# Norms in the projection's stage, bias tables as inputs, an eleventh slot, and a new plan of the expert units in a hybrid decoder step

### What is the reference?

```
xn   = rmsnorm(x, norm1)
proj = xn @ w_in                      # conv q/k/v of group A, z, b, a | nsa q, kv, win, gates of group B
A    = gated_delta(conv(proj), state)                     # 4 heads, 128 x 128 states
q    = rmsnorm(q, q_norm) * 64**-0.5 ; k = rmsnorm(k, k_norm[stream])   # per head of 64 columns
B    = gates * (compressed + selected + window attention of q, k, v, with bias rel_tab[bucket(dist)])
h    = x + concat(A, B) @ w_o
xn   = rmsnorm(h, norm2)
s    = (xn @ peer_wq) . sub_keys ; top 16 of 128 x 128 keys for each of 8 heads -> eid, gate
y    = h + sum over 128 picks of gate * gelu(xn . u[eid]) * v[eid]
```

### What was edited?

- The norms of queries and keys move into project_stage. For each tile ScalarE makes 14 squares of 64 columns with their sums, VectorE a scale, ScalarE one square root, VectorE a reciprocal and 14 scalings in place. They stand between the jobs of the following tiles. The columns of the queries are laid out on the host in the order that the transposes want.
- The three bias tables are made on the host and are inputs. keys_stage loads them with three DMAs, and nobody waits for them there. Its squares, sums, gains, the table and the turning round are gone.
- The stores of key and value rows (17 DMAs) move to delta_stage. The 4 MB copy of win_sample becomes the last DMA of keys_stage, and is waited for only at the kernel's end. The gates' way through DRAM stays, and is waited for in the sample stage.
- In attend 0 VectorE no longer starts with the page rows (they need the page table's DMA). They are made at its end.
- norm2's gain is loaded as one row of 4 KB in each route, and TensorE spreads it into PSUM with two matmuls against a row of ones.
- SLOTS is 11 instead of 10, so AHEAD is 6. The mixed activations are split in two buffers to make room.
- PLAN: units in (attend 1, route 1, attend 2, route 2, attend 3, route 3, sample, route 4) go from (30, 68, 46, 68, 58, 68, 110, 34) to (26, 58, 42, 62, 50, 64, 144, 36).

```diff
@@ project_stage, scalar
+            def squares(m):
+                r = ROWS[m]
+                act.wait_ge(out_a, 2 * (m + 1))
+                act.wait_ge(out_v, 2 * (m + 1))
...
+                for i, g in enumerate(g for lo, hi in GAINS for g in range(lo, hi)):
+                    c = C_NQ + g * HD
+                    last = act.activation(places[m][0:r, i * HD:(i + 1) * HD], S.h_tok[0:r, m, c:c + HD], ACT.Square,
+                                          accum_out=rs[0:r, m, g:g + 1])
+                last.then_inc(hsq_ok, 1)
+            def root(m):
+                act.wait_ge(hms_ok, m + 1)
+                act.activation(rs[0:ROWS[m], m, :], rs[0:ROWS[m], m, :], ACT.Sqrt).then_inc(hroot_ok, 1)
...
+                if 5 <= j < 4 * TILES + 4 and j % 4 == 1:
+                    squares(j // 4 - 1)
+                if 5 <= j < 4 * TILES + 4 and j % 4 == 3:
+                    root(j // 4 - 1)
@@ project_stage, vector
+                if 8 <= j <= 4 * TILES + 4 and j % 4 == 0:
+                    norm_heads(j // 4 - 2)
@@ keys_stage, sync
+            sp.dma_start(S.bias[:, :, :].rearrange("p h k -> p (h k)"), I["bias_p"]).then_inc(S.bias_in, 16)
+            sp.dma_start(S.bias_s[:, :], I["bias_s"]).then_inc(S.bias_in, 16)
+            sp.dma_start(S.bias_w[:, :], I["bias_w"]).then_inc(S.bias_in, 16)
             sp.wait_ge(gate_ok, 1)
...
+            sp.dma_start(O["win_sample"][0, :, 0:WIN - DEC_SEQ], I["state_win_kv"][0, :, DEC_SEQ:WIN])\
+                .then_inc(S.rows_out, 16)
@@ attend_prompt_stage, vector
+            step(dve.memset(lc[:, :, :], 0.0))
             if m == 0:
-                dve.wait_ge(table_in, 16)
...
+                dve.wait_ge(S.bias_in, 16 * 3)
@@
-SLOTS, D_SLOTS = 10, 5
+SLOTS, D_SLOTS = 11, 5
@@
-PLAN = [("attend", 0, 0), ("route", 0, 20), ("attend", 1, 50), ("route", 1, 118), ("attend", 2, 164), ("route", 2, 232),
-        ("attend", 3, 290), ("route", 3, 358), ("sample", 4, 468), ("route", 4, 502)]
+PLAN = [("attend", 0, 0), ("route", 0, 20), ("attend", 1, 46), ("route", 1, 104), ("attend", 2, 146), ("route", 2, 208),
+        ("attend", 3, 258), ("route", 3, 322), ("sample", 4, 466), ("route", 4, 502)]
@@ route_stage, tensor
+            pe.wait_ge(gain_in, 16)
+            pe.wait_ge(one_ok, 1)
+            for part in range(2):
+                mm = pe.matmul(pq[part][0:r, :], row_one[:, 0:r], gain[:, part * 512:part * 512 + 512],
+                               start=True, stop=True)
```

More of the change, by code:

```diff
@@ L115, in project_stage @@
         xs = a.sb("xs", [P, 2, D_MODEL])
+        places = [spare[:, D_MODEL * (i + 1):D_MODEL * (i + 1) + 14 * HD] for i in range(2)]
+        places = [places[m % 2] for m in range(TILES - 1)] + [
+            xs[:, :, :].rearrange("p a b -> p (a b)")[:, 2 * TOK:2 * TOK + 14 * HD]]
         sqs = xs[:, :, :].rearrange("p a b -> p (a b)")[:, 0:2 * TOK].rearrange("p (a t) -> p a t", a=2)
@@ L265, in taps, with norm_heads @@
                 ins.then_inc(taps_ok, 1)
+            def norm_heads(m):
+                r = ROWS[m]
+                dve.wait_ge(hroot_ok, m + 1)
+                dve.reciprocal(rs[0:r, m, :], rs[0:r, m, :]).then_inc(hinv_ok, 1)
+                dve.wait_ge(hinv_ok, m + 1)
+                for i, (lo, hi) in enumerate(GAINS):
+                    for g in range(lo, hi):
+                        h = S.h_tok[0:r, m, C_NQ + g * HD:C_NQ + (g + 1) * HD]
+                        dve.scalar_tensor_tensor(out=h, in0=h, scalar=rs[0:r, m, g:g + 1],
+                                                 in1=S.gq[0:r, :] if i == 0 else S.gk[0:r, i - 1, :],
+                                                 op0=ALU.mult, op1=ALU.mult)
+            dve.memset(rs[:, :, :], 1.0).then_inc(rs_ok, 1)
             normalise(0)
+            dve.wait_ge(S.gains_in, 32)
+            dve.tensor_scalar(S.gq[:, :], S.gq[:, :], SCALE, None, ALU.mult).then_inc(gq_ok, 1)
+            dve.wait_ge(gq_ok, 1)
             for j, (kind, m, c) in enumerate(jobs):
@@ L540, in _ @@
             sp.dma_start(s0[:, :, :, :], I["state_gdn"][0].rearrange("b h k v -> k b h v")).then_inc(s0_in, 16)
+            for m in range(TILES - 1):
+                rows = slice(m * P, (m + 1) * P)
+                sp.dma_start(O["kv_rows_prompt"][0, 0, rows].rearrange("t s g d -> t (s g d)"),
+                             S.h_tok[:, m, C_KV:C_WIN]).then_inc(stored, 16)
+                sp.dma_start(O["win_prompt"][0, 0, rows].rearrange("t s g d -> t (s g d)"),
+                             S.h_tok[:, m, C_WIN:C_G]).then_inc(stored, 16)
+            sp.dma_start(O["kv_rows_sample"][0].rearrange("b t s g d -> (b t) (s g d)"),
+                         S.h_tok[0:NSAMP, TILES - 1, C_KV:C_WIN]).then_inc(stored, 16)
+            for b in range(DEC_BATCH):
+                sp.dma_start(O["win_sample"][0, b, WIN - DEC_SEQ:WIN].rearrange("t s g d -> t (s g d)"),
+                             S.h_tok[b * DEC_SEQ:(b + 1) * DEC_SEQ, TILES - 1, C_WIN:C_G]).then_inc(stored, 16)
             sp.wait_ge(st_ok, NP * GH)
@@ L1021, in _ @@
-            for m in range(TILES - 1):
-                sp.wait_ge(hn_ok, m + 1)
-                rows = slice(m * P, (m + 1) * P)
-                sp.dma_start(O["kv_rows_prompt"][0, 0, rows].rearrange("t s g d -> t (s g d)"),
-                             S.h_tok[:, m, C_KV:C_WIN]).then_inc(stored, 16)
-                sp.dma_start(O["win_prompt"][0, 0, rows].rearrange("t s g d -> t (s g d)"),
-                             S.h_tok[:, m, C_WIN:C_G]).then_inc(stored, 16)
-            sp.wait_ge(hn_ok, TILES)
@@ L1109, in _ @@
             vrep = pv[:, :].rearrange("p (g d) -> p g d", g=GROUPS)
-            for g in range(GROUPS):
-                for j in range(PH):
-                    h = g * PH + j
-                    last = dve.tensor_scalar(S.vbd[:, h, :], vrep[:, g, :], S.head_rows[:, h:h + 1], None, ALU.mult)
+            for h in range(NH):
+                last = dve.tensor_scalar(S.vbd[:, h, :], vrep[:, h // PH, :], S.head_rows[:, h:h + 1], None, ALU.mult)
             step(last)
@@ L1146, in _ @@
                 act.activation(S.qT[:, :, m * P:m * P + r], pT[m % 2][:, :, 0:r], ACT.Copy).then_inc(qT_ok, 1)
-            for h in range(0, NH, 2):
-                act.wait_ge(back_mm, h + 1)
-                act.activation(S.bias[:, h, :], pb[0][:, :], ACT.Copy).then_inc(back_a, 1)
         @block.gpsimd
         def _(pool):
+            pool.memset(S.gates[:, :, :], 0.0).then_inc(gz_ok, 1)
             pool.memset(S.qbd[:, :, :, :, :], 0.0).then_inc(qbd_ok, 1)
-            pool.memset(S.gates[:, :, :], 0.0).then_inc(qbd_ok, 1)
-            pool.memset(turn[:, :], 0.0).then_inc(turn_ok, 1)
-            pool.wait_ge(turn_ok, 1)
-            pool.affine_select(out=turn[:, :], in_=turn[:, :], compare_op=ALU.not_equal, fill=1.0,
-                               base=1 - P, pattern=[[1, P]], channel_multiplier=1).then_inc(turn_ok, 1)
-            pool.wait_ge(gain_ok, 1)
-            pool.wait_ge(sq_ok, TILES)
-            for m in range(TILES):
-                r = ROWS[m]
-                h = S.h_tok[0:r, m, C_NQ:C_NQ + W].rearrange("p (g d) -> p g d", d=HD)
-                pool.tensor_tensor(h, h, gain[0:r, :, :], ALU.mult).then_inc(hg_ok, 1)
-            pool.wait_ge(hn_ok, TILES)
             for i, c in enumerate((C_KV + 3 * P, C_WIN + P)):
@@ L1191, in _ @@
             mm.then_inc(cmp_mm, 1)
-            pe.wait_ge(turn_ok, 2)
-            pe.wait_ge(back_in, 16)
-            for h in range(NH):
-                if h >= 2:
-                    pe.wait_ge(back_v if h % 2 else back_a, h // 2)
-                pe.matmul(pb[h % 2][:, :], turn[:, :], back[:, h, :], start=True, stop=True).then_inc(back_mm, 1)
 def load_windows(sp, I, win, win_in, bb, b):
@@ L1383, in _ @@
             dve.tensor_tensor(oc[:, 0, :, :], oc[:, 0, :, :], occ[:, :, :], ALU.add).then_inc(o_ok, 1)
+            if m == 0:
+                dve.wait_ge(table_in, 16)
+                dve.wait_ge(row_ok, 1)
+                step(dve.tensor_copy(rowf[:, :], row[:, :]))
+                step(dve.tensor_scalar(S.page_row[:, :], table[:, :], float(P), rowf[:, 0:1], ALU.mult, ALU.add))
             ex.dve(dve, n1)
@@ L1940, in _ @@
         def _(sp):
+            sp.dma_start(gain, I["norm2"]).then_inc(gain_in, 16)
             if m >= 2:
@@ L2023, in _ @@
             step(dve.reciprocal(rstd[0:r, :], rt[0:r, :]))
-            if m == 0:
-                dve.wait_ge(ex.gain_in, 16)
-            dve.scalar_tensor_tensor(out=xn, in0=hres, scalar=rstd[0:r, 0:1], in1=ex.gain[0:r, :],
-                                     op0=ALU.mult, op1=ALU.mult).then_inc(xn_ok, 1)
+            dve.wait_ge(gain_mm, 1)
+            for part in range(2):
+                c = slice(part * 512, part * 512 + 512)
+                last = dve.scalar_tensor_tensor(out=xn[:, c], in0=hres[:, c], scalar=rstd[0:r, 0:1],
+                                                in1=pq[part][0:r, :], op0=ALU.mult, op1=ALU.mult)
```

(1 more changed line is left out.)

235 lines of the change are left out of this document (87 added, 148 removed).

### What did one profiled run look like?

How to read it: one execution, slowest core, us unless ns; L and a number is a source line. 1 busy time by engine, 2 the same in 40 slices (tenths; PEclk the granted TensorE clock), 3 DMA queues, 4 the chain that set the end, 5 groups by cost and what they waited for, 6 DMA issues and landing times. The chain is left out here.

```text
span 2296.2 us, 19158 instructions
## 1 busy us (share of the span) xinstructions
PE 1612.6 (70%) x5416; PEld 842.9 (37%) x5416; DVE 1478.7 (64%) x3475; ACT 483.2 (21%) x1218; POOL 833.1 (36%) x740
## 2 busy tenths in 40 slices
PE   6999579727617776877677777667766576676767
PEld 3558469625303333333323333322332333321221
DVE  3113444363288877988768988867956657673764
ACT  1002231122103411234111234211212102111211
POOL 0001136030024433434434445533466464642442
PEclk9999779955858878889888989889877777778989
DMA  4101100033458999989999989999989999998997
GB/s 183 69 4 37 41 1 1 5 125 136 147 215 333 389 395 419 401 348 377 417 417 419 409 345 411 417 418 418 408 331 353 377 348 372 415 366 322 360 420 322
DMA packets 113502, 671.25 MB, mean 292 GB/s; under 512 B 13631, under 2 KB 19039, under 8 KB 43702
## 3 DMA queue, kind: packets, MB, share of 16 engines
q0 software_dynamic: 83456, 587.24, 63.7%
q1 hardware_dynamic: 29942, 82.79, 9.8%
HBM read 662.69 MB, written 10.80 MB: 293 GB/s over the span
## 5 line engine op out<-in xcount | busy, mean ns | idle before, releaser
L1755 POOL DMA_INDIRECT ex_uv<-in_peer_uv_dram,ex_pick x544 | 666.1, 1224 | 973.7 <-PE ex_out L1845 420.0
L1845 PE MATMUL ex_out<-ex_uv,ex_diag 128*128 128x512 f32 (+1 forms) x1420 | 776.5, 692 | 336.8 <-ACT ex_diag L1827 298.3
L1770 DVE CUSTOM_DVE_ANT_0 ex_uv<-ex_uv,ex_xn 128x1024 f32<-128x1024 f32 x544 | 656.5, 1220 | 214.9 <-DMA ex_uv<-in_peer_uv_dram,ex_pick 191.5
L1845 PEld LDWEIGHTS ex_out<-ex_uv,ex_diag 128*128 128x128 f32 (+1 forms) x1420 | 280.0, 210 | 766.6 <-ACT ex_diag L1827 466.3
L1789 DVE SCALAR_TENSOR_TENSOR ex_hres<-ex_uv,ex_w,ex_hres 128x1024 f32<-128x1024 f32 x189 | 241.4, 1277 | 0.3 <-DVE ex_w L1780 0.3
L1815 ACT ACTIVATE ex_ge<-ex_dots 128x2 f32<-128x2 f32 x272 | 55.3, 203 | 881.9 <-DVE ex_dots L1770 881.8
L1827 ACT ACTIVATE ex_diag<-sc_ident,ex_w 128x128 f32<-128x128 f32 x323 | 126.0, 390 | 167.4 <-DVE ex_w L1780 167.4
L1967 PE MATMUL r_acc<-ex_ring,mx_mixT 128*128 128x512 f32 (+1 forms) x160 | 87.8, 692 | 38.0 <-DMA ex_ring<-in_w_o_dram 30.4
L1967 PE MATMUL r_pq<-ex_ring,r_xnT 128*128 128x512 f32 (+1 forms) x160 | 83.9, 668 | 24.3 <-DMA ex_ring<-in_peer_wq_dram 14.4
L183 POOL TENSOR_TENSOR pj_xs<-sg_cs 128x544 f32<-128x544 f32 x8 | 8.7, 1092 | 205.2 <-ACT sg_cs L203 205.2
L339 PE MATMUL pj_acc<-sw_w_rest,mx_mixT 128*128 128x512 f32 (+3 forms) x200 | 79.8, 546 | 0.0
(11 more groups left out here) (451 smaller groups left out, 2011.7 us busy)
## 6 DMA issues: line engine op xcount, KB each, us to landing
ex_ring<-in_w_o_dram SPq DMA_DIRECT2D x40, 512.0 KB, 11.9
ex_ring<-in_peer_wq_dram SPq DMA_DIRECT2D x40, 512.0 KB, 8.1
ex_uv<-in_peer_uv_dram,ex_pick POOLq DMA_INDIRECT x544, 11.0
pj_w_conv<-in_w_in_dram SPq DMA_DIRECT2D x3, 2048.0 KB, 8.1
sw_w_rest<-in_w_in_dram SPq DMA_DIRECT2D x5, 912.0 KB, 17.6
as_win<-in_win_rows_dram SPq DMA_DIRECT2D x8, 512.0 KB, 8.4
out_dram<-in_state_win_kv_dram SPq DMA_DIRECT2D x1, 4064.0 KB
sg_cs<-in_w_in_dram SPq DMA_DIRECT2D x3, 912.0 KB, 9.4
```

The costliest lines, as they stand in the source:

```text
L1755: pool.indirect_dma_start(self.uv[:, j % SLOTS, :], None, self.I["peer_uv"], bass.IndirectOffsetOnAxis(self.pick[:, m % 2, k:k + 1], 0))\
L1770: dve.tensor_tensor_reduce(u, u, self.xn[:, m % 2, :], 1.0, 0.0, ALU.mult, ALU.add, self.dots[:, n // BATCH % 2, at:at + 1])\
L1845: mm = pe.matmul(self.out[0:r, half, :], self.diag[:, i % D_SLOTS, 0:r], self.uv[:, s, c:c + 512], start=(j == ours[0]), stop=(j == ours[-1]))
```

### How fast was the old version?

| | us |
|---|---|
| median of 3 runs | 2308.37 |
| lowest and highest | 2302.9, 2322.43 |
| the profiled execution | 2297.93 |
| its span, first to last instruction | 2296.2 |

### Did it help?

The kernel now needs 2.9% less time.

| | before | after |
|---|---|---|
| median, us | 2310.91 | 2245.5 |
| lowest and highest | 2302.9, 2322.43 | 2237.6, 2251.87 |
| the profiled execution | 2297.93 | 2248.9 |

The ratio is 0.9712, with a 95% interval of 0.9657 to 0.9766: 67 us less, 54 to 79. In what follows a ratio is turned into us by 2310, the median of the kernel before. A ratio of the experiments has an interval of 0.003 to 0.005 to either side, so two of them can be told apart from about 12 us on, and one of them from the kernel after (0.0055) from about 15. Smaller steps rest on what the profiles show beside them.

A forecast was written before the change was run, and what follows sets the result against it. Bound by the gathers, with losses where engines that free slots are held up in the stage's own chain. Terms +1 - 39 - 3 - 1 + 6 - 35 = -71 us, median put at 2236; range 2192 to 2280.

The forecast's parts named there:

- Projection and keys_stage: Norms moved into the projection: +1 us, 0 to +4; keys_stage cut from 61.7 us to about 22.5: -39, -42 to -36.
- the delta stage: 17 more DMA issues on SP stand before a store due 150 us later, where SP waits anyway: 0 us.
- The squares: In the projection, 14 squares of 64 columns per tile on ScalarE, 0.37 us each, 5.2 us a tile, hidden.
- Attend 0 and route 0: VectorE starts without waiting for the page table's DMA, with thin cover for loads behind the 4 MB copy: -3 us, -4 to +7.
- The plan: Units moved from attends and routes 1 to 3 into sample and route 4: -1 us in sum, from -45 to +35.
- the store: At route 3's start SP's first store waits for y_ok, putting x and the ring back about 9 us: +6, 0 to +12.
- sample: The sample stage gains 34 units, claimed to cost +80 us, as its holes come from the same waits whatever the plan.
- The routes' 20 units: Units taken out of routes 1 to 3: 9 in the first 40% save 22 us, the other 11 save 24.
- the attends' 16: Units taken out of attend 1 to 3, at 2.50 us each where the DMA engines set the pace: -40 us.
- The eleventh slot: One more gather in flight shortens each of 33 holes by up to 2.5 us: -35 us, 0 to -57.
- the slot gives nothing: Rival for the unit part: slots come free late in bursts and holes only move, so 2272 us; chance 0.19.
- Everything fits: Rival: the slot takes its 57 us and sample's denser units fill most of what is left, 2190 us; chance 0.12.

### Why was the prediction right, and where its terms were off?

The forecast was 71 us less, and it was 67. Its parts did less well than their sum, and that the sum came within 4 us is luck: errors of 19 and 11 us stood against each other.

*Projection and keys_stage.* Forecast +1 and -39 and -3, together -41. The kernel with the old plan and 10 slots, which has only these, is 45 us faster (35 to 55). keys_stage took 23.8 for the 22.5 forecast. SP was named as what is late next, behind the bias tables, and the run with its loads and the copy moved bears it out: 10.4 us of the stage go with them. Of the delta stage I had said 0; the profile after seemed to say +8, and the two profiles of before are 12 us apart, so nothing over 0 is shown. The squares cost 0.24 us from one to the next, not the 0.37 estimated, so 3.4 us a tile for 5.2, and the last root's two table loads of 1.28 hid as said. The Trainium skill (ScalarE: Activation LUTs, "Table sets: the hidden batching unit") would have made them 2.7 us each; the trace of after has 1.28 again, with the root's call 1.32 us behind the end of the one before the load, and with either price they lay in idle time of ScalarE. The delta stage opens at 263.8 us for 263.4.

*Attend 0 and route 0.* As forecast: from the first matmul of attend 0 to the first dot product 113.4 us pass in after, 117.2 in before, so -4 for -3. The copy ahead of attend 0's loads did no harm.

*The plan*, forecast -1, and *the store*, +6: together +5, measured -6 by the ratios, and -4 by the stages. The term that was mis-sized most is sample. I had +80 for 34 units, because the holes come from the same waits of four groups whatever the plan is; it was +62 to +65. Half of what the DMA engines lost there did fill (48 to 24 us). That the denser units give each group's waits something to run beside is my reading, and isn't shown by a run of its own. The routes' 20 units were over-priced the other way, -46 forecast with the store's +6 beside it, -32 measured, and the attends' 16 at -40, measured -35. The store was forecast 9 us late at a cost of 6, and was 8.3 late at a cost of 2 to 3 by the stages, 6 by the ratio.

*The eleventh slot*, forecast -35, measured -11 with this plan and -16 with the old one. This is the step that failed, in its size. I took 2.5 us off each hole and then guessed at how many would not give it. After has 29 holes of 72.5 us in all, where 26.5 us were forecast if all gave it; before has 34 of 89.5 by the same count (the prediction's 33 of 84). In sample's four holes the mechanism is as forecast. The three longest, at the starts of the attends, did not move at all, because units had landed and waited when VectorE left. The condition stood in the prediction ("It gives nothing where TensorE or VectorE have not caught up since the hole before"), but I did not look it up per hole, and I took the length of the holes for time of the kernel, where sample's lost 10.5 us or more and the stage 5.5. The wait of the dot product for gathers, 191.5 us in the earlier trace rows, was the better measure: it fell by 30 us with the slot. From 9 to 10 slots the gain was 43 by the ratios and 30 in the unit part, so my 35 would have fitted one slot earlier.

The errors in slot (+19 to +24) and in plan and store (-9 to -11) and in the first part (-4) partly cancel. Of the rivals, "the slot gives nothing" (2272) is right for the holes at the attends' starts and wrong for sample's. "Everything fits" took sample's filling to be a companion of the slot's success, yet sample filled with little of the slot's help: 352.0 us with 10 slots and 349.9 with 11 for the 110 units, and 417.9 and 412.4 for the 144. The Trainium skill's rule (Perfetto Trace Analysis, "Optimization Strategy") that a repeating gap can mean too few buffers is borne out from 9 to 10 slots, by 30 to 43 us, and weakly from 10 to 11.

### What carries over to other kernels?

Before one prices a buffer, look at the moment at which the consumer turns away, and not at the one at which the gap begins: by then the transfers in flight have run out, whatever the cause. If data that has landed was already waiting when it left, the next buffer only holds one more piece that waits, and the three gaps here kept their 7 to 8.5 us. If the consumer had used each piece as it landed, the next buffer is one more transfer in flight, and took 1.5 to 3.5 us off each gap here. Both are read from seven gaps of one kernel. The other number to read is how long the consumer waits for data over the whole run: two thirds of its fall showed in the time. A stage in which the transfers often stand still takes more background work at less than the transfer's price (1.8 to 1.9 us here for a unit of 2.5), so load goes there first. And profile the kernel before twice: a difference of 8 us in a stage that the change hardly touches may be the clock's, as it was here.
